# Experts 4 to 11 of a mixture of 32 fetched in transfers of 4 MB instead of 2 MB

## The edit

Only experts 0 to 3 still come as 2 MB chunks into eleven places. The weights of experts 4 to 11 come as 24 transfers of 4 MB ("units") into five places of 4 MB: the four that experts 12 to 27 use, and a fifth of the neighbouring places at `o_bias` and `o_gates`; the eleventh place (`o_xs`) is not used after expert 3. The first five units each wait until both 2 MB places under them have been read; each later unit waits for the last step of the unit five before it. The load of the final gain into `o_bias` now waits for the last unit in the fifth place (step 136 of all, before step 120).

```diff
--- before.py
+++ after.py
@@ -71,6 +71,8 @@
 QUADS = 4
 TURNS = GROUP * STEPS // 4 // QUADS
 FIRST = 3
+SMALL = 4
+ROTATION = (1, 4, 2, 3, 0)
 
 
 K_ID, K_TRI, K_ONE, K_IOTA, K_FOLD, K_BAND = 0, 128, 256, 384, 448, 488
@@ -246,7 +248,7 @@
 
         ring_loaded = [sem(f"ring_loaded{i}") for i in range(FRING)]
         chunk_loaded = [sem(f"chunk_loaded{i}") for i in range(PLACES)]
-        quad_loaded = [sem(f"quad_loaded{i}") for i in range(QUADS)]
+        quad_loaded = [sem(f"quad_loaded{i}") for i in range(QUADS + 1)]
         chunks_used = sem("chunks_used")
         high_ready, low_ready, piece_used = sem("high_ready"), sem("low_ready"), sem("piece_used")
         x_loaded = [sem(f"x_loaded{b}") for b in range(TB)]
@@ -303,24 +305,39 @@
 
 
 
-        END = FIRST * GROUP * CHUNKS
+        END = SMALL * CHUNKS
         first = [*o_early, o_hT, o_bias, o_gates, o_att, o_att + CHUNK, o_split, o_split + CHUNK, o_xs]
         assert len(first) == PLACES and o_ring == o_att + SLOT and o_split == o_att + 2 * CHUNK
         place = [at(f"place{i}", off, CHUNK) for i, off in enumerate(first)]
-        quad = [at(f"quad{i}", o_quads + 2 * i * CHUNK, 2 * CHUNK) for i in range(QUADS)]
-
-
-        order = [c % PLACES for c in range(END - 2 * QUADS)] + [0, 1, 2, 3, 6, 7, 8, 9]
+        o_quad = [*(o_quads + 2 * i * CHUNK for i in range(QUADS)), o_bias]
+        assert o_gates == o_bias + CHUNK
+        quad = [at(f"quad{i}", o_quad[i], 2 * CHUNK) for i in range(QUADS + 1)]
+
+
+        order = [c % PLACES for c in range(END)]
+        inner = [0, 1, 2, 3, 6, 7, 8, 9]
         plan = []
         for c, i in enumerate(order):
             uses = [n for n in range(c) if order[n] == i]
             plan.append((i, len(uses) + 1, uses[-1] if uses else None))
-        halves = plan[END - 2 * QUADS:]
+        halves = [(i, order.count(i), None) for i in inner]
         slots = [(first[halves[2 * n][0]] - o_quads) // (2 * CHUNK) for n in range(QUADS)]
         assert sorted(slots) == list(range(QUADS))
         for n, (i, _, _) in enumerate(halves):
             assert first[i] == o_quads + (2 * slots[n // 2] + n % 2) * CHUNK
-        gain_free = 2 * (1 + max(c for c, i in enumerate(order) if first[i] == o_bias))
+
+
+        units = []
+        for m in range(3 * (FIRST * GROUP - SMALL)):
+            i = ROTATION[m % 5]
+            if m < 5:
+                halved = [p for p in range(PLACES) if first[p] in (o_quad[i], o_quad[i] + CHUNK)]
+                free = 2 * (1 + max(c for c, p in enumerate(order) if p in halved))
+            else:
+                free = SMALL * STEPS + 4 * (m - 4)
+            units.append((i, m // 5 + 1, free))
+        written = [sum(i == n for i, _, _ in units) for n in range(QUADS)]
+        gain_free = SMALL * STEPS + 4 * (1 + max(m for m, (i, _, _) in enumerate(units) if i == QUADS))
 
         block = ctx.enter_context(nc.Block())
 
@@ -411,6 +428,9 @@
                 chunk(c // CHUNKS, c % CHUNKS, place[plan[c][0]], chunk_loaded[plan[c][0]])
                 if c == PLACES - 2:
                     sp.dma_start(b2s, b2).then_inc(b2_loaded, 16)
+            for m, (i, _, free) in enumerate(units):
+                sp.wait_ge(chunks_used, free)
+                sp.dma_start(quad[i], w12[SMALL + m // 3, m % 3, :, :]).then_inc(quad_loaded[i], 16)
             sp.wait_ge(chunks_used, gain_free)
             sp.dma_start(gfin, final_norm.partition_broadcast(P)).then_inc(gfin_loaded, 16)
 
@@ -1415,6 +1435,11 @@
 
                 if isinstance(g, int):
 
+                    if SMALL <= g * GROUP + i < FIRST * GROUP:
+                        n, loads, _ = units[3 * (g * GROUP + i - SMALL) + j // 4]
+                        if j % 4 == 0:
+                            pe.wait_ge(quad_loaded[n], 16 * loads)
+                        return quad[n][:, (j % 4) * SLOT:(j % 4 + 1) * SLOT]
                     if g < FIRST:
                         n, loads, _ = plan[(g * GROUP + i) * CHUNKS + j // 2]
                     else:
@@ -1427,7 +1452,8 @@
                 c = (i * STEPS + j) // 4
                 if j % 4 == 0:
                     former = FIRST if isinstance(r, int) else FIRST + 1
-                    pe.wait_ge(quad_loaded[slots[c % QUADS]], (r * GROUPS + g) * (16 * TURNS) + 16 * (c // QUADS + 1 - former * TURNS))
+                    n = slots[c % QUADS]
+                    pe.wait_ge(quad_loaded[n], (r * GROUPS + g) * (16 * TURNS) + 16 * (c // QUADS + 1 - former * TURNS + written[n]))
                 return quad[slots[c % QUADS]][:, (j % 4) * SLOT:(j % 4 + 1) * SLOT]
 
             def scatter(experts):
```

## What the kernel has to compute

```python
def moe(h, w_router, b_router, w1, b1, w2, b2):
    ...
    out = jnp.zeros((b * s, d), jnp.float32)
    for e in range(N_EXPERTS):
        gu = hf @ w1[e] + b1[e]
        g_ = jnp.minimum(gu[:, :D_FF].astype(jnp.float32), SWIGLU_LIMIT)
        u_ = jnp.clip(gu[:, D_FF:].astype(jnp.float32), -SWIGLU_LIMIT, SWIGLU_LIMIT)
        act = (g_ * jax.nn.sigmoid(SWIGLU_ALPHA * g_) * (u_ + 1.0)).astype(h.dtype)
        out = out + combine[:, e:e + 1] * (act @ w2[e] + b2[e]).astype(jnp.float32)
    return out.reshape(b, s, d).astype(h.dtype)
```

## The kernel as it stood

| what | value |
|---|---|
| time, median of three runs (lowest to highest) | 1088.45 us (1088.25 to 1088.91) |
| span of the profiled execution, first to last instruction (its own time is not listed) | 1087.2 us |
| TensorE matmuls busy | 1021.8 us, 94% of the span |
| 4 MB transfers of weights | 48, median 29.4 us from issue to landing |
| 2 MB transfers of weights | 93, median 21.5 us from issue to landing |
| bytes moved | 437.88 MB, mean 403 GB/s over the span |
| chain that ended last | TensorE 74%, DMA 21% |

### One profiled run, no edit

How to read it: one execution, slowest core, us unless ns; L and a number is a source line. 1 busy time by engine, 2 the same in 40 slices (tenths; PEclk the granted TensorE clock), 3 DMA queues, 4 the chain that set the end, 5 groups by cost and what they waited for, 6 DMA issues and landing times.

```text
span 1087.2 us, 12200 instructions
## 1 busy us (share of the span) xinstructions
PE 1021.8 (94%) x4995; PEld 502.9 (46%) x4995; DVE 328.7 (30%) x724; ACT 201.2 (19%) x343; POOL 10.8 (1%) x14
## 2 busy tenths in 40 slices
PE   9999999999999999999989899898989898999896
PEld 7987785334343434343434343434343343434342
DVE  6966574222222222222122222121121221121223
ACT  6565642101110111011101110110010100110012
POOL 0000020000000000000000000000000000000000
PEclk9999999999999999999999999999999999999999
DMA  8786769999999999999999999999999999999994
GB/s 339 272 351 254 289 258 386 396 433 430 428 433 430 430 430 429 432 431 438 427 435 432 433 435 433 435 432 435 428 436 429 434 434 434 433 428 429 428 430 178
DMA packets 29719, 437.88 MB, mean 403 GB/s; under 512 B 4616, under 2 KB 5296, under 8 KB 7664
## 3 DMA queue, kind: packets, MB, share of 16 engines
q1 hardware_dynamic: 29392, 436.80, 94.9%
q10 hardware_dynamic: 288, 0.52, 0.1%
HBM read 436.26 MB, written 2.11 MB: 403 GB/s over the span
## 4 chain that ended last, share of the span: by engine, by line
PE 74%; DMA 21%; DVE 2%; issue 1%; ACT 1%; POOL 0%; SPq 0%; ACTq 0%; DVEq 0%; POOLq 0%
PE bank L1517 30%; DMA quad<-in_w 18%; PE bank L1566 15%; PE bank L1149 6%; PE bank L1150 5%; PE bank L1151 5%; PE bank L1404 3%; DMA place<-in_w 3%; PE bank L1360 1%; PE bank L1460 1%; PE bank L1547 1%; PE bank L1481 1%; PE bank L1306 0%; PE bank L1526 0%; PE bank L1488 0%
## 5 line engine op out<-in xcount | busy, mean ns | idle before, releaser
L1517 PE MATMUL bank<-quad,r 128*64 128x512 f32 x1024 | 236.9, 620 | 20.3 <-DMA quad<-in_w 20.2
L1517 PE MATMUL bank<-place,r 128*64 128x512 f32 x960 | 210.4, 594 | 5.2 <-DMA place<-in_w 5.2
L1517 PEld LDWEIGHTS bank<-quad,r 128*64 128x64 f32 x1024 | 79.8, 142 | 167.7 <-issue 163.1
L1026 DVE TENSOR_SCALAR r<-bank 128x512 f32<-128x512 f32 x32 | 22.1, 692 | 398.3 <-PE bank L1517 386.0
L1517 PEld LDWEIGHTS bank<-place,r 128*64 128x64 f32 x960 | 67.4, 137 | 137.9 <-issue 130.1
L1566 PE MATMUL bank<-quad,r 128*64 128x512 f32 x512 | 113.4, 595 | 8.6 <-issue 5.5
L1057 DVE TENSOR_TENSOR ysl<-bank,ysh 64x512 fp32r<-64x512 f32 x62 | 42.7, 689 | 254.9 <-ACT ysh L697 253.9
L1566 PE MATMUL bank<-place,r 128*64 128x512 f32 x480 | 106.3, 594 | 7.7 <-issue 7.0
L682 ACT ACTIVATE r<-r 128x512 f32<-128x512 f32 x31 | 19.6, 632 | 453.5 <-DVE r L1026 453.5
L697 ACT ACTIVATE ysh<-bank 64x512 fp32r<-64x512 f32 x62 | 36.6, 591 | 225.5 <-PE bank L1566 224.7
L749 DVE TENSOR_TENSOR wl<-ring,wh 128x1024 fp32r<-128x1024 f32 (+1 forms) x52 | 64.0, 1241 | 37.4 <-ACT wh L526 36.9
(11 more groups left out here) (227 smaller groups left out, 851.2 us busy)
## 6 DMA issues: line engine op xcount, KB each, us to landing
quad<-in_w SPq DMA_DIRECT2D x48, 4096.0 KB, 29.4
place<-in_w SPq DMA_DIRECT2D x93, 2048.0 KB, 21.5
ring<-in_w_front SPq DMA_DIRECT2D x24, 1024.0 KB, 5.4
place<-in_w SPq DMA_DIRECT2D x2, 1024.0 KB, 33.7
place<-in_w_last SPq DMA_DIRECT2D x1, 2048.0 KB, 35.0
place<-in_w_last SPq DMA_DIRECT2D x2, 1024.0 KB, 33.7
ring<-in_w_idx SPq DMA_DIRECT2D x4, 384.0 KB, 5.5
xs<-in_x SPq DMA_DIRECT2D x2, 512.0 KB, 8.8
```

Of the source, the lines that this page charges most:

```text
L1026: nc.vector.tensor_scalar(gclip, GA[:, :], LIMIT, None, ALU.min).then_inc(gclip_ready, 1)
L1517: ins = mm(bk[part, :], xgT[i // 2 % 2][:, k, own], w[:, c1:c1 + HALF], start=False, stop=k == KD - 1)
```

## Forecast, written ahead of the run

The prediction took the stream of weights to bound the kernel; a gain of 1.8 us from the rate less 1 us for the handover gave about 1087.6 us, no difference of note, between 1086.0 and 1089.8 us.

## Timing with the edit

The kernel needs nearly the same time, 0.13% more.

The change made the kernel a little slower. Over 20 runs each the median went from 1088.83 to 1090.47 us; the ratio, estimated from all these runs, is 1.0013 with a 95% interval of 1.0007 to 1.0019, which is 1.4 us (0.8 to 2.1). The two medians alone differ by 1.6 us.

The account below looks back on a forecast made before the run.

Parts of the forecast that it names:

- The stream of weights bounds the kernel: Where the change acts, DMA share is 1.00 or 1.01 from 300 us on; bytes left, rate and dry queue time count.
- Larger transfers run at 433 instead of 430 GB/s: Experts 4 to 11: 29.03 us per expert instead of 29.26, a gain of about 1.8 us over eight experts.
- The handover: At the second and fifth unit: two or so dips of 0.5 to 1 us cost about 1 us in all.
- Counting landings back: From 566.61 us, 24 chunks landed at about 255.4 us; 5.5 us of stream left at the second unit's issue, about 259.6.
- The later wait for the final gain: At the gain's load: two units still on their way or unread, so the wait should cost nothing.

## Looking back

### Why the prediction was wrong

The main cause of the outcome: the stream of weights, which sets the end, was fed too late at three points: the second and the fifth of the 24 transfers of 4 MB, and the load of the final gain. The loss there, about 2.5 us by the rates of 255 to 345 and 480 to 505 us (423 and 415 GB/s, where the kernel before moved 430 and 433), is more than the 0.9 us that the larger transfers gave back from 345 to 480 us. With the waits at these points undone and nineteen of the 24 transfers left at 4 MB, 255 to 345 us moved 431 GB/s and the kernel took 1088.61 us against 1088.70 before (ratio 0.9998, 0.9989 to 1.0007); with the waits kept and each transfer split into two of 2 MB that stretch moved 424 GB/s and it took 1090.85 against 1089.49 (ratio 1.0011, 1.0002 to 1.0020).

The prediction was 1087.6 us, no difference of note, in a range of 1086.0 to 1089.8 us; the measured median is 1090.47 us. Point by point:

- *The stream of weights bounds the kernel, and what is lost in it is paid at the end.* Right. With one of the five places taken away, TensorE was as busy from 255 to 345 us as before the change (87.06 us of 90), yet the stream fell from 430 to 379 GB/s there and the kernel ended 8.3 us later (ratio 1.0076).
- *Larger transfers run at 433 instead of 430 GB/s, 1.8 us for eight experts.* Right in the rate where the stream was undisturbed: 433 from 345 to 480 us, 430 before, and 431 with the units split. There it gave 0.9 us in 135 us; at that rate the 24 units, 24 x 9.7 = 233 us, would have been worth 1.6 us, but only without the dips. In the timed runs this gain does not stand out.
- *The handover, from 2 MB to 4 MB transfers, costs about 1 us, at the second and the fifth unit of 4 MB.* The places and the mechanism were right, the term was too small. The two stretches of 20 us around them (260 to 280 and 280 to 300 us) moved 412 GB/s each instead of 432, 20 x 20/432 = 0.9 us each, 1.9 us together. Each dip lies in the 0.5 to 1 us that I gave it, but the sum took two of them at the low end. Counting landings back from late in the kernel at a steady rate I put 5.5 us of stream ahead of each of these units; the landings of the trace leave 2.9 and 3.6 us. The count has the 24th transfer of 2 MB land at about 255.4 us, but the trace of the kernel before shows it landed 14.3 us after its issue at 238.6, at 252.9 us:

```profile
L350 SPq DMA_DIRECT2D place<-in_w x1: 328/328/328, 238.6 to 238.6; - x1
...
DMA to landing us min/median/max: 14.3/14.3/14.3
```

- *The later wait for the final gain costs nothing, since two units are then still on their way or unread.* This is the step that failed. Two were unread, but one of them had already landed, and a landed unit feeds the queue no longer. The load was issued at 484.4 us, with 5.4 us of stream left ahead of it, and landed 7.6 us later (25.0 us before the change); the next 4 MB transfer stood behind its wait, issued at 485.1 us instead of 476.5. So 480 to 505 us moved 415 GB/s instead of 433, 1.0 us. With the load moved behind the transfers of experts 12 to 27 that stretch moved 435 GB/s and the kernel took 1089.7 us against 1089.49 (ratio 1.0003, 0.9994 to 1.0012, where the change had 1.0007 to 1.0019).

So the sum was a gain of 1.8 less 1 us; the traces give a gain of at most 1.6 less 1.9 and less 1.0 us, a loss of 1.3 us or somewhat more, and 1.4 us (0.8 to 2.1) were measured. The missed wait and the undersized handover weigh about the same. The base had moved as well: the median of before over 20 runs is 1088.83 us, 0.4 above the 1088.45 that the prediction started from.

The Trainium skill, page "DMA: Bandwidth & Descriptors", section "Where 436 GB/s comes from", puts the ceiling of the fabric into SBUF at 435.2 GB/s. The 433 GB/s of the 4 MB stages agree with it. An estimate from that page: over 430 GB/s, no size of transfer could have brought more than 1.2%.

### What to carry to other kernels

In a kernel bound by one stream, work out for each transfer how long before the landing of its predecessor it can be issued, and take the landings from the trace where it has them. Merging two transfers makes the merged one wait for the later of two buffers, and here that delay cost about 0.9 us each time the queue was short. Look also at small loads in the same in-order queue: their wait holds back whatever stands behind them. A few GB/s from larger transfers are soon eaten by two or three such points, so keep small pieces where the queue is shallow. Large ones where it is deep did no harm here, but their worth, about a microsecond, did not show in the timed runs.

### What the runs showed of the hardware

A stream can lose 5% while the busy share of the DMA engines hardly moves: from 260 to 280 us it read 0.99 with 412 GB/s, where the kernel before had 1.01 with 432. Inside a dip, from 290 to 295 us, it read 0.96 with 360 GB/s, where the kernel before had 1.02 with 436: 6% less share, 17% less rate. The rate showed the loss, the share only a part of it.

A transfer need not find the queue empty to cost time. Where units of 4 MB were issued 2.9 and 3.6 us before their predecessor landed, the 5 us around moved 364 and 360 GB/s. The units came in 10.2 and 11.1 us after it instead of 9.7, but a late landing alone does not show such a loss: the seventh unit, issued 10.0 us ahead, also came in 11.2 us after its predecessor, while 300 to 345 us moved 432 GB/s (before 430). From what lead on nothing is lost is not shown. With the first five units in halves and the gain's load moved, two whole units issued 5.0 and 4.6 us ahead came in 9.7 us after their predecessors; the gain's load with 5.4 us ahead of it, in the kernel after the change, began a dip.

The Trainium skill, page "DMA: Bandwidth & Descriptors", section "Anatomy of one DMA — SWDGE (gpsimd) path", gives a DMA on that path a fixed cost of about 2 us beside its bytes. These transfers come from SyncE instead, and from 300 to 400 us the kernel before moved 430 GB/s in transfers of 2 MB, 4.9 us each, with no room for 2 us more; so no such cost shows while the queue is deep.
